# A two-layer diffusion backbone on one core: convolution taps dealt out anew, the convolution's norm placed inside the gate products, K turned first, the opening run block by block

### What is the reference?

```python
mod = silu(c) @ w_ada[l] + b_ada[l]                 # six vectors of 1024, for latent and for context
h   = rmsnorm(x, g_mix) * (1 + scale1) + shift1
p   = h @ w_in[l]                                   # q, k, v, conv a and g, gates ga and gc
q, k = rope(rmsnorm(q)), rope(rmsnorm(k))           # 16 query heads, 4 key heads, width 64
attn = softmax(q k^T / 8) v
z   = a * sigmoid(g)
z   = depthwise_conv(z, width 31) + db              # per channel, along the tokens
z   = silu(layernorm(z)) @ w_conv_o
x   = x + gate1 * ((sigmoid(ga) * (attn @ w_attn_o) + sigmoid(gc) * z) @ w_out)
```

### What does the change do?

- The first eight chunks of the modulation are loaded in pairs (a shift and a scale for the same two blocks), x and few constants before them and the rest of the constants behind. Both chunks of the first phase are multiplied together, block by block, as the pairs arrive.
- The first tap of each block, with the bias, goes from VectorE to ScalarE (`open_conv`). The other taps follow a plan by phase and layer (`TAP_PLAN`); some are now in the second half of ag_a, and in layer 0's attention the blocks reach tap 15 and not 16.
- K is normed, doubled (on ScalarE) and turned ahead of the queries; two groups of queries follow, then the first two scores, and the other query groups after them.
- The result of attn_o is taken from PSUM by ScalarE. The sum over the convolution's blocks is built by additions, six of the blocks between the halves of ga. The spreads of the mean and of the variance over the partitions stand in the middle of a gate product (`between`), and a `w_hi` and `w_lo` of conv_o are made before the last normalisation.

```diff
-TAPS_Q, TAPS_KV, TAPS_ATT = 12, 20, 16
-TAPS_AO = (TAPS_KV + TAPS) // 2
-TAPS_AO2 = (TAPS_ATT + TAPS + 1) // 2
+TAPS_ATT = (15, 16)
+TAP_PLAN = ({"ag_a": {1: ((0, 1, 10),)}, "q": {0: ((0, 10, 22),), 1: ((1, 1, 12),)}, "kv": {0: ((1, 12, 20),)},
+             "attn_o": {0: ((0, 22, 31), (1, 20, 25)), 1: ((1, 25, 31), (2, 15, 23))},
+             "ga": {0: ((2, 23, 31), (3, 15, 19)), 1: ((3, 19, 31),)}},
+            {"ag_a": {1: ((0, 1, 8),)}, "q": {0: ((0, 8, 16),), 1: ((1, 1, 9),)}, "kv": {0: ((0, 16, 23), (1, 9, 20))},
+             "attn_o": {0: ((0, 23, 31), (1, 20, 24)), 1: ((1, 24, 31), (2, 16, 21))},
+             "ga": {0: ((2, 21, 31),), 1: ((3, 16, 31),)}})
...
-                    for j in range(ADA_FIRST):
-                        if j % 2 == 0:
-                            sp.dma_start(ada_first[:, j // 2], A["w_ada"][0].rearrange("(t p) c -> p t c", p=P)[:, :, ds(j * CC, 2 * CC)]).then_inc(
-                                ada_first_loaded[j // 2], 16)
-                        if j == ADA_FIRST - 1:
+                    sp.dma_start(x[:, :, 0:SEQ], A["x_t"].rearrange("(k p) t -> p k t", p=P)).then_inc(x_loaded, 16)
+                    sp.dma_start(x[:, :, SEQ:TOK], A["ctx_t"].rearrange("(k p) t -> p k t", p=P)).then_inc(x_loaded, 16)
+                    for dst, nm in ((ident, "ident"), (vecs, "vecs"), (b_ada, "b_ada"), (strip_sum, "strip_sum")):
+                        sp.dma_start(dst[:], A[nm]).then_inc(consts_loaded, 16)
+                    for m in range(ADA_FIRST):
+                        if m == 2:
                             load(name, l, 0, wait=False)
-                        if j == 1:
-                            sp.dma_start(x[:, :, 0:SEQ], A["x_t"].rearrange("(k p) t -> p k t", p=P)).then_inc(x_loaded, 16)
-                            sp.dma_start(x[:, :, SEQ:TOK], A["ctx_t"].rearrange("(k p) t -> p k t", p=P)).then_inc(x_loaded, 16)
-                        if j != 0:
-                            continue
-                        for dst, nm in ((ident, "ident"), (rope, "rope"), (dw, "dw"), (vecs, "vecs"), (g_final, "g_final"),
-                                        (qk_gain, "qk_gain"), (b_ada, "b_ada"), (strip_sum, "strip_sum")):
...
                 for k in range(KT):
+                    if nrm == 0:
+                        if k % 2 == 0 and k:
+                            ada_copy(k, 0)
+                            ada_copy(k + 1, 1)
+                        act.wait_ge(scale_ready, k // 2 + 1)
                     act.wait_ge(unit_done, nrm * KT + k + 1)
...
-                        ada_copy(j, j % 2)
-                        if j == ADA_FIRST - 2:
-                            root(0, TOK)
-                    split(0, 0, 0, first=True)
+                    ada_copy(0, 0)
+                    ada_copy(1, 1)
+                    root(0, TOK)
+                    for s in range(2):
+                        split(s, s, 0, first=True)
...
-                phase("ag_a", l, e_ag("ag_a"))
+                def open_conv(first, evacs):
+                    act.wait_ge(evac[1], evacs)
+                    for k in (first, first + 1):
+                        nc.scalar.activation(conv[:, k, 0:T].rearrange("p (g t) -> p g t", g=T // SEQ), zpad[:, k, 0:T // SEQ, 0:SEQ], ACT.Identity,
+                                             bias=vecs[:, 2, l, k:k + 1], scale=dw[:, l, k, 0:1]).then_inc(conv_opened, 1)
+                for i in range(2):
+                    phase("ag_a", l, e_ag("ag_a"), i, i + 1)
+                    if (l, i) == (0, 0):
+                        act.wait_ge(late_loaded, 4 * 16)
+                    open_conv(2 * i, BASE["ag_a", l] // 2 + i + 1)
                 phase("q", l, e_q)
...
-                phase("ag_b", l, e_ag("ag_b"))
-                for g, (kind, t, a) in enumerate(turn_groups(l)):
-                    if (l, g) == (0, 2):
-                        ada_copy(ADA_TURNS, "early")
-                    if g % 2 == 0:
-                        act.wait_ge(turn_done, turn_base(l) + g + 1)
-                        nc.scalar.activation(turn_out(g, l), ps[:, 6, :].rearrange("p (b c) -> p b c", b=4), ACT.Copy).then_inc(turn_copied[0], 1)
+                for i in range(2):
+                    phase("ag_b", l, e_ag("ag_b"), i, i + 1)
+                    if i == 0:
+                        act.wait_ge(k_normed, l + 1)
+                        for a in range(2):
+                            ins = nc.scalar.activation(k_dup[:, :, :, a, :], kv_tm[:, :, 0:KVW].rearrange("p t (h d) -> p t h d", d=HD), ACT.Copy)
+                        ins.then_inc(k_copied, 1)
+                    open_conv(KT // 2 + 2 * i, BASE["ag_b", l] // 2 + i + 1)
+                def copy_turn(g):
+                    act.wait_ge(turn_done, turn_base(l) + g + 1)
+                    nc.scalar.activation(turn_out(g, l), ps[:, 6 + g % 2, :].rearrange("p (b c) -> p b c", b=4), ACT.Copy).then_inc(turn_copied[g % 2], 1)
+                for g in range(K_GROUPS):
+                    copy_turn(g)
+                if l == 0:
+                    ada_copy(ADA_TURNS, "early")
+                copy_turn(K_GROUPS)
...
+                        ins = nc.scalar.activation(prob_of(u)[:, h2, 0:K], ps[:, 2 + j, 0:K], ACT.Exp, bias=nbias[:, j:j + 1],
+                                                   accum_out=rowsum[:, j:j + 1])
+                    ins.then_inc(exp_done, 1)
+                for u, g in enumerate(range(FIRST_GROUPS, len(turn_groups(l)), 2)):
+                    copy_turn(g)
+                    if u < 2:
+                        exp(u)
+                early = min(2, (len(turn_groups(l)) - FIRST_GROUPS) // 2)
                 for i in range(U + 4):
-                    if i < U:
-                        K = len(unit(l, i)[2]) * P
...
-                phase("attn_o", l, none)
+                def e_ao(i, n, s):
+                    act.wait_ge(mm_done, n + 1)
+                    nc.scalar.activation(merged[:, ds(i * 4 + 2 * s, 2), 0:T], ps[:, 2 * s:2 * s + 2, 0:T], ACT.Copy).then_inc(evac[s], 1)
+                phase("attn_o", l, e_ao)
                 phase("ga", l, e_ga)
-                phase("gc", l, e_gc, 0, 1)
+                n0 = BASE["gc", l]
+                split(n0 + 1, 1, n0 // 2)
+                e_gc(0, n0, 0)
+                if l == 0:
+                    ada_copy(ada_number("gc", l, 0), "late")
+                split(n0 + 2, 0, n0 // 2 + 1)
                 for k in range(KT):
                     act.wait_ge(cent_done, l * KT + k + 1)
                     nc.scalar.activation(conv_sq[:, k, 0:T], conv[:, k, 0:T], ACT.Square).then_inc(csq_done, 1)
-                phase("gc", l, e_gc, 1, 2)
+                e_gc(0, n0 + 1, 1)
+                split(n0 + 3, 1, n0 // 2 + 1)
+                e_gc(1, n0 + 2, 0)
+                if l == 0:
+                    ada_copy(ada_number("gc", l, 1), "late")
                 load_sqrt()
...
+            def first_norm(T, scale):
+                add_squares(normed, T, 0, KT, 0)
+                def scales(b):
+                    for m in (2 * b, 2 * b + 1):
+                        ada_add(m, chunk=ada_first_chunk(m))
+                    dve.wait_ge(mods_done, 2 * b + 2)
+                    k = slice(2 * b, 2 * b + 2)
+                    V.scalar_tensor_tensor(out=scale1[:, k, :], in0=mods[:, scale * KT + 2 * b:scale * KT + 2 * b + 2, :], scalar=1.0,
+                                           in1=vecs[:, 0, 0, k].unsqueeze(2).to_broadcast([P, 2, 2]), op0=ALU.add, op1=ALU.mult).then_inc(scale_ready, 1)
+                def unit(k):
+                    V.tensor_tensor(normed[:, k, 0:T], x[:, k, 0:T], ps[:, norm_bank(0), 0:T], ALU.mult).then_inc(unit_done, 1)
+                scales(0)
+                make_diag(std_done, 1, T).then_inc(diag_done, 1)
+                for s in range(2):
+                    split(s, s)
+                dve.wait_ge(spread_done, 1)
+                for k in range(KT // 2):
+                    unit(k)
+                for b in range(KT // 2):
+                    if b:
+                        scales(b)
+                    for k in (2 * b, 2 * b + 1):
+                        dve.wait_ge(h_hi_done, k + 1)
+                        V.tensor_tensor(h_lo[:, k, 0:T], normed[:, k, 0:T], h_hi[:, k, 0:T].bitcast(f32), ALU.subtract).then_inc(h_ready, 1)
+                    if b == 0:
+                        for k in range(KT // 2, KT):
+                            unit(k)
...
+                def planned(name):
+                    def run(i, s):
+                        runs = []
+                        for pair, a, b in TAP_PLAN[l][name].get(i, ()):
+                            mid = (a + b) // 2
+                            runs += [(2 * pair + o, mid if s else a, b if s else mid) for o in range(2)]
+                        if runs:
+                            taps(*runs)
+                    return run
+                def phase_taps(name, evacuate):
+                    for i in range(COUNT[name, l] // 2):
```

(130 more changed lines are left out.)

127 lines of the change are left out of this document (55 added, 72 removed).

### What did one profiled run look like?

The page is one execution under the profiler, slowest core; times in us unless marked ns, Lnnn a source line. Parts: engine busy times, 40 slices in busy tenths (PEclk is TensorE's granted clock), DMA queues, the critical chain, the costliest instruction groups (busy, mean ns, idle before and its releaser), DMA issues.

```text
span 2596.5 us, 35720 instructions
## 1 busy us (share of the span) xinstructions
PE 2399.6 (92%) x12864; PEld 1974.2 (76%) x12865; DVE 1849.0 (71%) x1980; ACT 1394.6 (54%) x1320; POOL 0.7 (0%) x8
## 2 busy tenths in 40 slices
PE   6998889798999998978877999999999999999997
PEld 3886567576787886965876788888888888888886
DVE  3487989554232334778964888888888888889896
ACT  4233732334333334346344677777777777677774
POOL 0000000000000000000000000000000000000000
PEclk6999999898999998989987899999999999999999
DMA  6423023233334333630543799989999999999994
GB/s 236 146 98 113 1 66 129 97 98 105 129 123 144 90 98 107 212 109 12 167 146 133 273 372 330 378 318 367 329 364 336 359 339 356 343 351 345 337 360 171
DMA packets 334791, 557.53 MB, mean 215 GB/s; under 512 B 9856, under 2 KB 169344, under 8 KB 334720
## 3 DMA queue, kind: packets, MB, share of 16 engines
q1 hardware_dynamic: 334720, 556.57, 60.6%
HBM read 555.49 MB, written 1.05 MB: 214 GB/s over the span
## 4 chain that ended last, share of the span: by engine, by line
PE 46%; DVE 10%; ACT 2%; issue 2%; DVEq 1%; ACTq 0%
PE ps L1349 31%; PE ps L1644 11%; DVE w_lo L1259 2%; DVE conv L992 2%; PE ps L1605 1%; DVE w_lo L829 1%; DVE x L1283 1%; PE ps L1629 1%; ACT w_hi L757 1%; DVE nbias L1042 1%; ACT w_hi L507 0%; ACT normed L567 0%; ACT h_hi L570 0%; DVE e_hid L1270 0%; PE ps L1486 0%
## 5 line engine op out<-in xcount | busy, mean ns | idle before, releaser
L1259 DVE TENSOR_TENSOR w_lo<-moe_raw,w_hi 128x2048 fp32r<-128x2048 f32 x252 | 575.4, 2289 | 65.0 <-ACT w_hi L757 58.5
L757 ACT ACTIVATE w_hi<-moe_raw 128x2048 fp32r<-128x2048 f32 x216 | 413.8, 1919 | 141.0 <-PE ps L1349 96.8
L1349 PE MATMUL ps<-w_hi,xe_hi 128*128 128x512 f32 x1008 | 399.6, 396 | 12.5 <-DVE w_lo L1259 6.7
L1349 PE MATMUL ps<-w_lo,xe_hi 128*128 128x512 f32 x1008 | 394.0, 391 | 0.0
L1349 PE MATMUL ps<-w_hi,xe_lo 128*128 128x512 f32 x1008 | 393.5, 390 | 0.0
L1349 PE MATMUL ps<-h_hi,w_hi 128*128 128x512 f32 (+1 forms) x864 | 327.3, 379 | 62.1 <-DVE w_lo L829 47.0
L829 DVE TENSOR_TENSOR w_lo<-raw,w_hi 128x2048 fp32r<-128x2048 f32 x106 | 242.5, 2290 | 198.3 <-ACT w_hi L507 198.3
L1259 DVE TENSOR_TENSOR w_lo<-raw,w_hi 128x2048 fp32r<-128x2048 f32 x126 | 288.7, 2291 | 55.0 <-ACT w_hi L757 26.9
L1349 PE MATMUL ps<-h_lo,w_hi 128*128 128x512 f32 (+1 forms) x864 | 319.3, 370 | 0.0
L1349 PE MATMUL ps<-h_hi,w_lo 128*128 128x512 f32 (+1 forms) x864 | 318.6, 369 | 0.0
L507 ACT ACTIVATE w_hi<-raw 128x2048 fp32r<-128x2048 f32 x106 | 202.4, 1910 | 168.9 <-PE ps L1349 160.6
(11 more groups left out here) (270 smaller groups left out, 3526.7 us busy)
## 6 DMA issues: line engine op xcount, KB each, us to landing
moe_raw<-in_w_moe_down SPq DMA_DIRECT2D x126, 1024.0 KB, 6.9
moe_raw<-in_w_moe_gate SPq DMA_DIRECT2D x108, 1024.0 KB, 6.7
raw<-in_w_moe_up SPq DMA_DIRECT2D x108, 1024.0 KB, 6.7
raw<-in_w_in SPq DMA_DIRECT2D x44, 1024.0 KB, 5.2
ada_raw<-in_w_ada SPq DMA_DIRECT2D x40, 1024.0 KB, 6.6
raw<-in_w_moe_gate SPq DMA_DIRECT2D x18, 1024.0 KB, 7.3
moe_raw<-in_w_moe_up SPq DMA_DIRECT2D x18, 1024.0 KB, 7.8
raw<-in_w_ff_gate SPq DMA_DIRECT2D x11, 1024.0 KB, 5.3
```

What stands on the lines that cost most here:

```text
L757: nc.scalar.activation(moe_parts(slot_)[0], moe_slot(slot_), ACT.Copy).then_inc(hi_done, 1)
L1259: V.tensor_tensor(lo, moe_slot(slot_), hi.bitcast(f32), ALU.subtract).then_inc(lo_done, 1)
L1349: ins = mm(out, lhs, rhs, start=first and a == 0, stop=last and a == len(parts) - 1)
```

### How long did it take before?

| | before |
|---|---|
| median of three runs | 2598.92 us |
| the profiled execution's own time | 2598.34 us |
| its span in the profile | 2596.5 us |
| TensorE busy | 2399.6 us (92%) |
| VectorE busy | 1849.0 us (71%) |
| ScalarE busy | 1394.6 us (54%) |
| granted clock of TensorE, mean | 0.958 |

### What was predicted before the run?

The prediction took TensorE to set the time over about the first 1340 us, its idle time being winnable: 14 + 11 + 12 + 5 + 14 = 56 us, less 9, gives 47 us, so 2552 us, between 2530 and 2576.

### Faster or slower?

Faster: a run takes 1.6% less time than it did.

| | before | after |
|---|---|---|
| median | 2599.59 us (4 runs, 2598.61 to 2600.28) | 2557.09 us (4 runs, 2555.81 to 2559.88) |
| ratio | | 0.9844 (95% interval 0.9832 to 0.9855) |
| the profiled execution's own time, its span | 2598.34, 2596.5 us | 2556.9, 2555.1 us |
| granted clock of TensorE, mean | 0.958 | 0.969 |

The account below looks back on a forecast made before the run.

Parts of the forecast that it names:

- Opening, 14 us of the 26 us that TensorE idled: Opening: running both first products block by block as pairs of modulation chunks land wins 14 of 26 us idle.
- Attention of layer 0, 6 us for eight taps off VectorE and 5 us for the turns: Layer 0's attention, paced by VectorE: eight 750 ns taps leaving it give 6 us, turns where K waited for query norms 5.
- Convolution norm in layer 0, 12 us: Layer 0's gate products, 15.2 us idle: spread sum, statistics inside the products and evacuation on ScalarE give 12 us.
- Fewer taps in kv, 5 us: Layer 0's kv, where VectorE had 16 taps a chunk: fewer taps give 5 us.
- Layer 1, half of layer 0's 28 us, 14 us: Layer 1's mixing: same waits, but attn_o and ga stay bound by VectorE; half of layer 0's 28 us, 14 us.
- Less 9 us for new waits on ScalarE: Deduction of 9 us for new waits on ScalarE, which takes over openings, copies and K.
- The rival, 60 chunks each 0.5 us late behind ScalarE: ScalarE's splits fall behind its additions; some 60 chunks start 0.5 us late, nothing won: 2629 us; chance of slower 0.04.

### Why the prediction held as a sum, and which steps of it failed

The largest cause of the 42.5 us, 18 us of them: TensorE waited at two places for weights whose split (into `w_hi` and `w_lo`) stood in VectorE's order behind convolution work, and the change took that work away from there. These are TensorE's waits for `w_lo` in layer 0 (total, times, longest), before and after, first from the end of kv to the end of ag_b, the second half of the convolution's inputs:

```profile
PE ps L1349 <- DVE w_lo L829: 6.0, 1, 6.0
PE ps L1456 <- DVE w_lo L887: 0.7, 1, 0.7
```

and then from the gate products gc to the first chunk of conv_o:

```profile
PE ps L1349 <- DVE w_lo L829: 9.5, 3, 7.8
PE ps L1456 <- DVE w_lo L887: 3.0, 3, 1.4
```

With the old dealing of the taps and the old one-piece sum put back, and all else changed, the kernel took 2575.25 us instead of 2557.09, 18 us, the most of any part. The sum alone is 9 us of it (2566.23 us): one reduction of 7.3 us stood ahead of the split for the second gate product, where now two additions of 0.7 us stand. The other half is the dealing, eight taps fewer behind kv's last chunk above all, where the stage to ag_b is 6.7 us longer with them. The norm's old place cost 4 us (2561.31 us), less than the timed runs tell apart, but 7.8 us in its stage of the profile; the first taps and attn_o's evacuation (its copy out of PSUM) back on VectorE cost 6 us (2563.21 us). All these put back together cost 26 us (2582.71 us). The rest, 14 us against the kernel before run beside it and 17 us by difference, is left to the opening, the order of the turns and K's doubling, and how it divides among them is open (below).

- *Opening, 14 us of the 26 us that TensorE idled.* Failed. ag_a, the first phase, ended 0.8 us earlier. The step took the idle time as the price and asked only when the modulation chunks land. The first product did start 13.4 us earlier. But four modulation chunks, multiplied ahead of it before, now stand between its blocks, two stretches of 3.4 us, so the first pair of products took 32.2 us instead of 26.0 and ended 7.2 us earlier. And both products run block by block end together, so neither weight buffer came free ahead: TensorE idled 3.2 us through the split of the third chunk, and ran the third product at a granted clock that fell to 1.2 GHz, 13.9 in place of 11.2 us. With only the first product block by block and the second behind it, ag_a ended another 6.2 us earlier.
- *Attention of layer 0, 6 us for eight taps off VectorE and 5 us for the turns.* Both terms too large; the stage gained 3.1 us. The turns' old order put back alone left the time at 2556.55 us: K first brings the first score 2.6 us forward and the query turns behind it delay the third by 3.3 us. Of the eight taps, only four left by the dealing, and with them put back the stage is 2.6 us longer, close to their 4 x 0.75 us: that much passed through. The other four are first taps, of 0.54 us each; back on VectorE they made the stage only 0.3 us longer.
- *Convolution norm in layer 0, 12 us.* Right in mechanism and nearly in size: 17.1 us from gc to conv_o, less 2.9 us lost in attn_o and ga, where the plan puts up to 16 taps on a chunk and not 14 (with the old dealing and sum these two phases took 99.7 us, with the old sum alone 102.1, changed 102.2). Its two parts were shown apart, 7.8 us for the norm's place and 8.0 us for the sum. The fall of the clock behind each wait, which the term didn't count, is in both: the product behind the 7.8 us wait took 13.4 us before and 12.1 after, 0.9 us of which is the norm's spread that now stands inside it, and conv_o's first 13.7 and 11.5.
- *Fewer taps in kv, 5 us.* Right: 7.1 us to the end of ag_b.
- *Layer 1, half of layer 0's 28 us, 14 us.* The number came out, 15.1 us, but by other places than the step named. It held attn_o and ga there bound by VectorE; they gained 6.5 us (65.6 to 59.1), of which 2.2 were lost again with the old dealing and sum put back, and 1.8 with the first taps and the evacuation back on VectorE. The stretch from ag_a to ag_b, where layer 0 had its gain in kv, gained 0.1 us. The attention gained 6.1 us, which is open.
- *Less 9 us for new waits on ScalarE.* Failed in sign. ScalarE's idle time took the work in, and with the first taps and the evacuation back on VectorE the kernel is 6 us slower. This term and the 21 us too many for opening and attention made up for each other in the main, so 47 us came near 42.5 by luck, through two errors.
- *The rival, 60 chunks each 0.5 us late behind ScalarE.* Not seen: the waits for `w_lo` fell from 54.9 to 40.8 us.

What stays open: the kernel in which only the opening, K first with the scores amid the turns, and K's doubling on ScalarE are changed is 14 us faster than the one before, while the old turn order costs nothing in the changed kernel and the opening gave 0.8 us by its profile. Half of the 14 us stands between ag_b and attn_o of layer 1, 80.7 us before and 73.8 us there; the granted clock in that stretch was 0.89 and 1.00. But the kernel before with only the norm's place changed, which has none of these parts, took 78.3 us there at a clock of 0.91, so some of the difference is not theirs. With all changed but the turn order it took 75.4 us, at 0.95. These are single profiles, and the opening and the turns were not put on the kernel before one by one, so what each brings there is not shown.

### What carries over to other kernels?

An engine at 70% of the span can still set the time in its order: look for the split, or whatever feeds the busiest engine, and count what stands directly ahead of it in its queue, and in the queue of the engine that feeds it. Two products that share their data block by block also end together; with two weight buffers one of them should end first. A unit moved ahead of a chain (a first score) is worth what the chain's next step can use.

### What did the runs show of the hardware?

- The clock multiplied waits. In the stage from gc to conv_o TensorE idled 11.5 us less, but the stage is 17.1 us shorter; the granted clock rose from 0.87 to 1.00 of 2.4 GHz. In the opening of the changed kernel it fell to half, 1.2 GHz, behind 3.2 us of idling between two products, and the next product took 13.9 us where its successor took 11.2.
- A sum over eight blocks: one reduction of 128 x 4096 elements took 7.2 to 7.3 us, seven additions of 128 x 512 took 4.9 us together, and could be spread. The Trainium skill, "VectorE: DVE Perf Modes", section "Rules for kernel authors", calls `tensor_reduce` the slowest operation of VectorE and advises restructuring; these rows agree as far as the reduction was the slower of the two.
- A table load on ScalarE took 1.28 us and the next activation began 0.01 us behind it. The Trainium skill, "ScalarE: Activation LUTs", section "What ACT_TABLE_LOAD costs", measures 1283 ns for the load and adds some 1380 ns of drain to every switch; the first agrees, of the second nothing shows: with the old dealing of the taps, between kv and ag_b, an activation ended at 189.95 us, the load began at 189.97 and ended at 191.25, and the next activation began at 191.26. An estimate from the page's figures gives 5.3 us for the two switches between kv and ag_b; the two loads measured there give 2.6 us.
